# The two gathering feed-forward layers of a four-layer model on Trainium2: 96 instead of 104 tokens by gathered rows, 160 instead of 152 by the dense path

### What does this kernel compute?

```python
def peer_ffn(x, w_query, sub_keys, down, up):     # x: 256 tokens x 1024
    q = (xt @ w_query).reshape(T, 8, 2, 64)
    s = jnp.einsum('thcd,cnd->thcn', q, sub_keys)  # 2 x 128 key scores
    sv, si = lax.top_k(s, 16)
    cand_s = (sv[:, :, 0, :, None] + sv[:, :, 1, None, :]).reshape(T, H, 256)
    cand_i = (si[:, :, 0, :, None] * 128 + si[:, :, 1, None, :]).reshape(T, H, 256)
    top_s, pos = lax.top_k(cand_s, 16)
    idx = jnp.take_along_axis(cand_i, pos, axis=-1)
    gate = jax.nn.softmax(top_s, axis=-1)
    ...
        a = jnp.einsum('thkd,td->thk', down[ib], xb)
        c = gb * jax.nn.gelu(a)
        return jnp.einsum('thk,thkd->td', c, up[ib])
```

### Which lines change?

96 tokens gather and 160 are dense. `DT_TOK` goes from 152 to 160, so every matmul of `hidden` and `back` has 160 columns, and the gates come in 40 groups instead of 38, a little closer together. The group of 8 tiles goes, with the 16 small transfers of its choices, its late rows (matmuls, copies and waits inside `back`), its accumulator, its fold matmul and its constants. 96 tiles are left. Places in the scratch buffer move to fit.

```diff
-DT_TOK = 152
-GT0, GT1, GT2 = 192, 160, 152
+DT_TOK = 160
+GT0, GT1 = 192, 160
...
-TILES0, TILES1, TILES2 = 64, 32, 8
-TILES = TILES0 + TILES1 + TILES2
+TILES0, TILES1 = 64, 32
+TILES = TILES0 + TILES1
...
-CUT = tuple(HALF + 3 + 31 * n // 20 for n in range(GROUPS))
+CUT = tuple(HALF + 3 + 3 * n // 2 for n in range(GROUPS))
...
-    return 0 if j < TILES0 else 1 if j < TILES0 + TILES1 else 2
+    return 0 if j < TILES0 else 1
...
-        ACC, GX = at4(3, D), at4(2, D)
+        ACC, GX = at4(2, D), at4(2, D)
...
                     back(s)
-                    if s == LATE_ROWS_AT:
-                        for k in range(KD):
-                            last = mm(bank[2 + k // 4][0:TILES2, (k % 4) * P:(k % 4 + 1) * P], HT[:, k, GT2:GT1], ident[:],
-                                      start=True, stop=True)
-                        last.then_inc(S["pair_rows"], 1)
-                    if s == LATE_ROWS_AT + 24:
-                        pe.wait_ge(S["pair_rows"], 8)
-                        for q in range(2):
-                            last = mm(bank[2 + q][:], pick8[0:TILES2, :], GX[0:TILES2, 0, q * 512:(q + 1) * 512], start=True, stop=True)
-                        last.then_inc(S["pair_rows"], 1)
...
-                    mm(bank[2 + q][0:GT1 - P, :], fold[:, 96:128], ACC[:, 2, q * 512:(q + 1) * 512], start=True, stop=True)
...
-                    if GBUF < j <= GBUF + 16:
-                        h = j - GBUF - 1
-                        pool.dma_start(picked[8 * h:8 * h + 8, :, TILES0 + TILES1:TILES],
-                                       pack[GT2 - P:GT1 - P, :, h * TILES2:(h + 1) * TILES2]).then_inc(pack_moved, 16)
...
-                    if j == LATE_ROWS_PAIR:
-
-                        act.wait_ge(S["pair_rows"], 6)
-                        for q in range(2):
-                            A(GX[0:TILES2, 0, q * 512:(q + 1) * 512], bank[2 + q][0:TILES2, :], ACT.Copy).then_inc(S["pair_rows"], 1)
-                    if j == LATE_ROWS_PAIR + 14:
-
-                        act.wait_ge(S["pair_rows"], 9)
-                        for q in range(2):
-                            A(GX[:, 0, q * 512:(q + 1) * 512], bank[2 + q][:], ACT.Copy).then_inc(S["pair_rows"], 1)
...
-                    if j == TILES0 + TILES1:
-                        dve.wait_ge(S["pair_rows"], 11)
```

More of the change, by code:

```diff
@@ L62 @@
 CHOICE_AT = 62
-LATE_ROWS_AT = 48
-LATE_ROWS_PAIR = 70
 PAIRS = NKEYS
@@ L150, in program @@
         zrow = sb("zeros", [P, T])
-        fold = sb("fold_parts", [P, 64 + 32 + 32])
-        pick8 = sb("pick_eight", [P, P])
+        fold = sb("fold_parts", [P, 64 + 32])
         pack = sb("choice_pack", [P, 2, P])
@@ L267, in program @@
         IT = scratch[:, 0:3 * DT_TOK].rearrange("p (w t) -> p w t", t=DT_TOK)
-        OH1 = scratch[:, 456:1992].rearrange("p (s t n) -> p s t n", s=3, n=P)
-        OH2 = scratch[:, 1992:3528].rearrange("p (s t n) -> p s t n", s=3, n=P)
-        LATE = scratch[:, 3528:3984].rearrange("p (s t) -> p s t", s=3)
+        OH1 = scratch[:, 480:2016].rearrange("p (s t n) -> p s t n", s=3, n=P)
+        OH2 = scratch[:, 2016:3552].rearrange("p (s t n) -> p s t n", s=3, n=P)
+        LATE = scratch[:, 3552:4032].rearrange("p (s t) -> p s t", s=3)
         act_g = scratch[:, 768:1280].rearrange("p (s n) -> p s n", n=T)
@@ L1010, in _ @@
                                    pack[GT0 - P:P, :, h * TILES0:(h + 1) * TILES0]).then_inc(pack_moved, 16)
-                pool.wait_ge(pack_moved, 16 * (22 * l + 2))
+                pool.wait_ge(pack_moved, 16 * (6 * l + 2))
                 for j in range(TILES):
@@ L1016, in _ @@
                                            pack[GT1 - P:GT0 - P, :, h * TILES1:(h + 1) * TILES1]).then_inc(pack_moved, 16)
-                    if GBUF < j <= GBUF + 16:
-                        h = j - GBUF - 1
-                        pool.dma_start(picked[8 * h:8 * h + 8, :, TILES0 + TILES1:TILES],
-                                       pack[GT2 - P:GT1 - P, :, h * TILES2:(h + 1) * TILES2]).then_inc(pack_moved, 16)
                     if j == TILES0:
-                        pool.wait_ge(pack_moved, 16 * (22 * l + 22))
+                        pool.wait_ge(pack_moved, 16 * (6 * l + 6))
                     if j >= GBUF:
@@ L1414, in hybrid @@
                     V.tensor_tensor(fold[:, 64:96], fold[:, 0:32], fold[:, 32:64], ALU.add).then_inc(bounds_done, 1)
[L1415 to L1420, removed]
+                    dve.wait_ge(bounds_done, 8)
                     dve.wait_ge(masks_ready, 1)
@@ L1669, in weigh @@
                     acc = ACC[:, group_of(j), :]
-                    if j in (0, TILES0, TILES0 + TILES1):
+                    if j in (0, TILES0):
                         V.tensor_scalar(acc, rows, c, None, ALU.mult).then_inc(S["pair_added"], 1)
```

### What did one profiled run look like?

One profiled execution on the slowest core, in us unless ns is written; L12 is line 12 of the kernel. 1 busy time (PEld: TensorE's weight loads), 2 busy tenths in 40 slices (PEclk: granted clock), 3 DMA queues, 4 the chain that ended last, 5 costly groups with the idle time before them and its releaser, 6 DMA issues.

```text
span 2566.1 us, 36447 instructions
## 1 busy us (share of the span) xinstructions
PE 2449.9 (95%) x14770; PEld 2032.4 (79%) x14770; DVE 1247.5 (49%) x2710; ACT 523.2 (20%) x1700; POOL 230.1 (9%) x256
## 2 busy tenths in 40 slices
PE   8999999998988999999999998889999999999998
PEld 7558999998888765699999888878566687876665
DVE  5734979964444385198798444445300010541001
ACT  2121235520111112022454111112000001420000
POOL 0000122121111000012212111100000000000000
PEclk9999999999999999999999999999999999879999
DMA  6303899999999522269999999983244442003443
GB/s 219 127 38 139 329 392 418 398 413 421 421 421 420 211 105 93 82 234 412 395 404 405 421 421 421 421 337 131 99 154 157 147 164 99 1 1 131 148 148 114
DMA packets 88105, 642.18 MB, mean 250 GB/s; under 512 B 11739, under 2 KB 14274, under 8 KB 15502
## 3 DMA queue, kind: packets, MB, share of 16 engines
q1 hardware_dynamic: 55596, 420.85, 41.9%
q0 software_dynamic: 31360, 218.33, 20.7%
q10 hardware_dynamic: 994, 0.82, 0.1%
HBM read 638.69 MB, written 1.06 MB: 249 GB/s over the span
## 4 chain that ended last, share of the span: by engine, by line
PE 78%; DMA 18%; DVE 3%; ACT 1%; issue 1%; SPq 0%; DVEq 0%; ACTq 0%
PE bank L786 20%; DMA weight_ring<-in_experts 18%; PE bank L538 9%; PE bank L552 9%; PE bank L560 9%; PE bank L808 7%; PE bank L503 4%; PE bank L515 3%; PE bank L797 3%; PE bank L911 2%; PE bank L465 1%; PE bank L469 1%; PE bank L960 1%; PE bank L527 1%; PE bank L979 1%; DVE hidden_T L1367 1%
## 5 line engine op out<-in xcount | busy, mean ns | idle before, releaser
L808 PE MATMUL bank<-arena,weight_ring 128*128 128x152 f32 x4096 | 555.8, 295 | 61.9 <-DMA weight_ring<-in_experts 61.9
L808 PEld LDWEIGHTS bank<-arena,weight_ring 128*128 128x128 f32 x4096 | 533.3, 190 | 85.3 <-issue 43.9
L786 PE MATMUL bank<-hidden_T,weight_ring 128*128 128x152 f32 x4096 | 544.1, 293 | 1.2 <-DMA weight_ring<-in_experts 1.2
L786 PEld LDWEIGHTS bank<-hidden_T,weight_ring 128*128 128x128 f32 x4096 | 532.9, 190 | 2.8 <-DMA weight_ring<-in_experts 2.3
L1662 DVE CUSTOM_DVE_ANT_0 arena<-arena 128x1024 f32<-128x1024 f32 x208 | 254.4, 1223 | 325.2 <-DMA arena<-in_expert_rows,choice_by_pair 324.8
L1026 POOL DMA_INDIRECT arena<-in_expert_rows,choice_by_pair x208 | 203.3, 977 | 864.7 <-DVE arena L1675 822.8
L1675 DVE SCALAR_TENSOR_TENSOR arena<-arena,pair_weights 128x1024 f32<-128x1024 f32 x202 | 258.7, 1281 | 21.7 <-ACT pair_weights L1180 21.2
L538 PE MATMUL bank<-hidden_T,weight_ring 128*128 128x256 f32 (+1 forms) x1088 | 240.5, 381 | 7.9 <-DVE hidden_T L1367 7.6
L552 PEld LDWEIGHTS bank<-hidden_T,weight_ring 128*128 128x128 f32 x1024 | 194.4, 190 | 55.0 <-issue 28.7
L538 PEld LDWEIGHTS bank<-hidden_T,weight_ring 128*128 128x128 f32 (+1 forms) x1088 | 201.5, 187 | 41.6 <-DVE hidden_T L1367 9.0
L552 PE MATMUL bank<-hidden_T,weight_ring 128*128 128x256 f32 x1024 | 231.3, 379 | 2.5 <-DVE hidden_T L1367 2.5
(11 more groups left out here) (340 smaller groups left out, 2086.3 us busy)
## 6 DMA issues: line engine op xcount, KB each, us to landing
weight_ring<-in_experts SPq DMA_DIRECT2D x256, 1024.0 KB
weight_ring<-in_mlp SPq DMA_DIRECT2D x64, 1024.0 KB
weight_ring<-in_dense_h SPq DMA_DIRECT2D x22, 2048.0 KB, 7.6
weight_ring<-in_dense_nsa SPq DMA_DIRECT2D x9, 2048.0 KB, 7.8
weight_ring<-in_dense_rg SPq DMA_DIRECT2D x7, 2048.0 KB, 7.7
arena<-in_expert_rows,choice_by_pair POOLq DMA_INDIRECT x208
arena<-distance_bias_scratch SPq DMA_DIRECT2D x2, 768.0 KB, 6.1
residual<-in_x SPq DMA_DIRECT2D x1, 1024.0 KB, 5.5
```

The source lines that it names most:

```text
L786: last = mm(bank[s % 3][:, 0:DT_TOK], w[:, k * P:(k + 1) * P], HT[:, k, 0:DT_TOK], start=k == 0, stop=k == KD - 1)
L808: last = mm(bank[4 + k // 2][:, (k % 2) * DT_TOK:(k % 2 + 1) * DT_TOK], w[:, k * P:(k + 1) * P], HACT[:, s, :], start=s == 0 and k % 2 == ...
```

### How long did it take before?

| | |
|---|---|
| time, median of 3 runs | 2564.48 us (2564.28 to 2564.83) |
| profiled execution, its time / span | 2567.89 / 2566.1 us |
| mean granted TensorE clock | 0.985 |
| busy: TensorE / VectorE / ScalarE / GpSimd | 95% / 49% / 20% / 9% |
| matmuls of `hidden` (L786), two layers | 544.1 us busy, 1.2 us idle before them |
| matmuls of `back` (L808), two layers | 555.8 us busy, 61.9 us idle before them, on weight loads |
| first layer: `hidden`, `back` begin, `back` ends | 241.2, 543.0, 855.4 us |

### Did it help?

Slower: a run takes 0.76% more time than it did.

The changed kernel takes 2587.66 us in the median of four runs (2582.3 to 3472.71), the kernel before 2564.65 us (2564.28 to 2565.36); the ratio is 1.0076, 95% interval 1.0061 to 1.0090: slower by 0.8%. One of the four runs was disturbed (3472.71 us, mean clock 0.693); it is in the median and not in the ratio, and the other three (2582.3, 2584.99, 2590.33 us) have their median at 2585 us. The profiled execution took 2584.99 us, its span is 2583.2 us.

A forecast was written before the change was run, and what follows sets the result against it. TensorE was taken to bound the hidden half and the DMA the back half; +13.9 +1.8 -0.9 -5.1 +0.9 = +10.6 us a layer, about +21 us for two, gave 2585 us; predicted 2584 us, between 2568 and 2592.

The forecast's parts named there:

- The hidden half: Hidden half of a layer, TensorE the limit: eight more columns +13.9 us, gate products +1.8 us, idle time perhaps -0.9 us.
- two gate products: Hidden half: two more gate products at 0.89 us each add 1.8 us a layer.
- idle time would absorb: Hidden half: about 0.9 us of idle time near 340 us may absorb some of the added time.
- The back half: Back half of a layer, DMA the limit: 5.1 us gained on eight loads, less 0.9 us on four loads.
- the first pace: Back half while gathers run: a gathered tile with a weight load takes 5.0 us.
- the second: Back half once gathers are over: TensorE's own pace, 4.36 us a load with 160 columns.
- loads that ran at TensorE's pace before: End of the back half: four loads already at TensorE's pace, costing 0.9 us more with the wider matmuls.
- The matmuls, copies and waits by which the third group's rows were brought up late: Back half: the late rows' matmuls sit inside DMA waits, and removing them brings nothing.
- The way to the other side: Back half: saved bytes shorten it in full, 20 us gained against 15 lost a layer, 2555 us; faster had 0.10.

### Why was the prediction right?

Forecast were 2584 us, between 2568 and 2592, and "slower" at 0.86; the kernel went from 2564.65 to 2585 us, by a ratio of 1.0076 (1.0061 to 1.0090). The mechanism was right in both halves of a layer, as the parts below show; that the sum came within 1 us of the time is partly luck, since the runs of the changed kernel themselves lie 8 us apart (2582.3 to 2590.33).

The main cause of the outcome: the 8 extra columns are paid in full where TensorE sets the pace, 14.2 and 15.2 us in the hidden halves of the two layers, and the 8.4 MB of gathers given up in a layer, 20 us of DMA time at 421 GB/s, return only 4.5 and 4.3 us in the back halves, where the wider matmuls take 0.4 and 1.0 us of it: 4.1 and 3.3 us are left. Together that is +10.1 and +11.9 us a layer in the profiled executions, where +10.6 was forecast.

- The hidden half. The forecast took 0.85 ns for a column from records of 152 and 256 columns, 6.8 ns for eight, and two gate products at 0.89 us: +15.7 us a layer, less 0.9 us that idle time would absorb. A record went from 129.5 to 136.0 ns, and the half from 301.8 to 316.0 us in the first layer. With the columns widened and all 104 tiles still gathered, the halves took 316.0 us as well, and 302.6 and 303.7 us with 152 columns and 96 tiles: the price is that of the columns and the gate groups, and fewer tiles make this half no shorter. By the records the columns are 2048 x 6.5 ns = 13.3 us of it and the gate groups 1.8; no run takes these two apart.
- The back half. The forecast was that a tile with a weight load costs 5.0 us while gathers run, that a load costs TensorE's 32 x 136.3 ns = 4.36 us once they are over, and that eight loads move from the first pace to the second: 5.1 us gained, less 0.9 us on loads that ran at TensorE's pace before, so 4.2 us. Measured are 4.1 and 3.3 us, 4.97 us for the first pace, and a last burst of 12 loads in place of 4. With the tiles taken away at 152 columns the back half fell by 6.6 and 7.0 us, with 5.0 - 4.14 us for each of eight loads giving 6.9. At 160 columns the same tiles are worth 4.5 and 4.3 us (312.6 and 313.2 us with all 104 tiles), with 4.97 - 4.37 us for each of eight loads giving 4.8: the slower TensorE's own pace, the less a tile that is left out returns.
- The matmuls, copies and waits by which the third group's rows were brought up late, inside the back half, were put at nothing, since they sat inside waits for transfers. With those and the 8 tiles gone and the columns left at 152, the back half came out at 305.6 and 305.2 us, where the sum without any gain from them gives 312.3 - 6.9 = 305.4.
- The way to the other side was that the bytes saved would shorten the back half in full, for 2555 us. It did not happen because the gathers are issued as fast as their buffers come free and take half of the DMA as long as there are any (1150 packets each for gathers and weight loads in 40 us). The weights reach TensorE too slowly during that time, at 4.97 us a load against the 4.37 us that it needs, and when the gathers are over TensorE cannot make up for it: the DMA fell from 421 to 278 GB/s in the 52 us of the last burst, in which TensorE waits for nothing.
- That this order, and not TensorE's work in the back half, holds the rest back was shown by spreading the same gathers, four tiles to five weight loads, over the whole of it: 308.1 and 308.9 us became 291.0 and 291.1 us, and the time 2552.63 us, a ratio of 0.9944 to the kernel before (0.9925 to 0.9963).

| | 104 tiles | 96 tiles | 96 tiles, spread |
|---|---|---|---|
| 152 columns | 2564.65 us | 2553.38 us | not run |
| 160 columns | 2592.98 us | 2585 us | 2552.63 us |

The 2564.65 and 2585 us come from one set of runs, the other three times from a second one, in which the kernel before took 2565.88 us. What the kernel before would gain from spreading its gathers at 152 columns was not tried, so how much of that is the change's stays open.

### What carries over to other kernels?

When two streams of transfers share the DMA and one of them feeds the engine that bounds the stage, bytes taken from the other stream can be worth only the difference between the two paces of that engine: here 0.6 us for each tile of 1 MB, whose transfer takes 2.5 us at 421 GB/s. That held while the gathers ended before the weights. Read the end of the stage first: a burst in which the engine waits for nothing and the DMA is below its rate is a sign that the transfers may lie in the wrong order, and holding the unhurried stream back by a wait on the hurried one's progress can be worth more than leaving bytes out: here 17 us a layer, against some 4 us for the 8.4 MB. A price in columns, taken from records of two widths where the engine has no idle time, came out well (6.8 ns forecast, 6.5 measured).

### What did the runs show of the hardware?

- Two queues with work on the same DMA engines got equal shares, 1150 packets and 8.39 MB each in 40 us at 420 GB/s; with one of them held back the other had 1279 packets to 1026, at the same total (421 GB/s).
- In the back half of the changed kernel the DMA was fully used as long as gathers ran (421 GB/s from 577 to 812 us), and yet the stage could be shorter, since 278 GB/s were moved in the 52 us behind them: a DMA share of 1.01 did not mean that the stage was as short as its bytes allow. 308.4 us at 395 GB/s became 291.3 us at 419 GB/s with the same bytes (122 MB).
- The granted clock of one and the same stretch differed between executions: between the two feed-forward layers, in work that the change leaves alone, TensorE was busy for all of 60 us in both profiled executions, at a mean clock of 0.97 in that of before and 1.00 in that of after. Behind that came 12 us in which it was idle for some 3 us in both, and then a group of 64 records that took 29.59 us at a mean clock of 0.93 (a mean of the two levels, 1.2 and 2.4 GHz) in the first and 27.73 us at 1.00 in the second. What made the clock fall is not shown. Such places made the difference of the two spans, 17.1 us, some 5 us smaller than the sum of the stages that the change touches.
